# Attention units in another order, and inverse softmax sums spread over rows by way of HBM instead of by products with ones

## The chip, the cores and the metric

The kernel runs on the 8 cores of one Trainium2 chip and does one inference step of a small hybrid decoder. The cores don't share the work evenly: each has a role. Core 0 computes the last 128 of the 1024 prompt tokens, for which it needs keys, values and recurrent states of all 1024; cores 2, 7 and 4 do the other parts of the prompt on shorter prefixes (896, 768 and 512 tokens), cores 1, 5 and 6 the sample batches, core 3 is idle. The metric is the device time in microseconds (us) of the slowest core, the median of several runs. Each core has five engines with a queue of their own: TensorE (PE), VectorE (DVE), ScalarE (ACT), GpSimd (POOL) and SyncE (SP), which issues most of the DMA transfers.

## What is computed

Of the reference only the attention of the prompt in layer 0 matters here: 8 heads, queries and keys of 96 elements, values of 64, causal, and the result multiplied by the gate of its branch.

```python
def prompt_attention(q, k, v):
    ...
    def blk(args):
        qi, bi = args
        s = jnp.einsum('bqhd,bkhd->bhqk', qi, k, preferred_element_type=F32)
        qpos = bi * qb_size + jnp.arange(qb_size)
        s = jnp.where(kpos[None, :] <= qpos[:, None], s, -jnp.inf)
        p = jax.nn.softmax(s, axis=-1)
        return jnp.einsum('bhqk,bkhd->bqhd', p.astype(v.dtype), v)
...
    o_b = attend(q, k, v).reshape(B, T, MLA_VW) * jax.nn.silu(g_b)
    y = jnp.concatenate([o_a, o_b], axis=-1) @ w_out
```

## The kernel before

On core 0 the layers run one after another as stages with a barrier between them: input projection and linear attention, the heads' queries and keys (`mla_heads`), the attention (`prompt_attention`), the output projection (`finish_even`), and the recurrent layer. The change is inside `prompt_attention`.

The 1024 query rows are 8 tiles of 128 (tile i sees i + 1 blocks of 128 keys). A *unit* (i, h) is as many heads of a tile as fill two PSUM banks with scores: `HEADS` says 4 heads for tiles 0 and 1, 2 heads for tiles 2 and 3, 1 head for tiles 4 to 7. Units of several heads are called narrow here, those of one head wide. `attention_units` lists the 44 units in the order in which all engines take them: tile 6, 7, 5, 4, 3, 2, 1, 0, so 32 wide units and then 12 narrow ones. A *group* is what is weighed at once: one narrow unit, or two wide units (a pair of heads). There are 28 groups.

PE's loop issues at step n the scores of unit n + 1 (`score`, into one of two PSUM buffers `s`), the transposes of unit n's weights (`turn`, 128 x 128 blocks in parts of four), and the value products of groups that are due by `slots` (`value`): a narrow group all at the step after its unit, a pair half at the step after its second unit and half one step later. At the end of a group PE also multiplies a matrix of ones with a diagonal matrix of the inverse sums, so that the inverse sum of each query stands in every row of the head; these are the ones-products. The result of a group has one of two PSUM buffers `po`.

DVE at step n takes the maxima of unit n + 1 (mask added, reduced, negated), inverts the sums of unit n, copies every second part of the transposed weights out of PSUM, and weighs the groups whose value products ended at step n - 1: inverse sum times gate, then times the value product, into `big`. ACT does the exponentials of unit n with their sums and copies the other parts. POOL writes the diagonals (`att_diag`, one 128 x 128 product of the identity for each head) and, between two groups, splits one piece of the next stage's weights. SP loads the gates (`gbT`), two weight pieces and the eight pieces of `gx`, and then waits for them.

The waits between the engines are semaphores: `exped` lets PE transpose a unit, `scored` lets DVE take its maxima, `maxed` lets ACT start, `inverted` lets POOL write the diagonal, `spread` lets PE use it, `valued` lets DVE weigh, `weighed` gives `po` back to PE. In the listing, line numbers are those of the profile.

Of the kernel before, what the change touches and what calls it, by code (L numbers as in the profile page):

```python
# [10 lines left out]
ALU = mybir.AluOpType  # L11
# [4 lines left out]
P = 128  # L16
# [10 lines left out]
VW = HG * DV  # L27
# [945 lines left out]
def attention_units(tiles):  # L973

    order = [tiles - 2, tiles - 1] + list(reversed(range(tiles - 2)))
    return [(i, h) for i in order for h in range(0, HM, HEADS[i])]

# [237 lines left out]
def prompt_attention(c, d, big, QT, KT, VB, gbT, s, causal, mx, out_w):  # L1215
# [31 lines left out]
    with ExitStack() as ctx:  # L1247
# [3 lines left out]
        rden = c.sb(ctx, "att_rden", [P, TILES * HM])  # L1251
        diag = c.sb(ctx, "att_diag", [P, 2, 4, P])
        gr = c.sb(ctx, "att_gr", [P, 2, P])
        pt = [c.ps(ctx, f"att_pt{i}", [P, 4, P]) for i in range(2)]
# [3 lines left out]
        turned, kept_act, kept_dve = c.sem("p_turned"), c.sem("p_kept_act"), c.sem("p_kept_dve")  # L1258
        valued, weighed = c.sem("valued"), c.sem("weighed")

        def heads(n):
# [12 lines left out]
        with nc.Block() as block:  # L1274
            @block.sync
            def _(sp):
                sp.dma_start(gbT[:, :, :], d["gbT"][:, 0:SEQ].rearrange("(j p) n -> p j n", p=P)).then_inc(gates_in, 16)
                for k in range(len(out_w.raw)):
                    out_w.load(sp, k)
                for t in range(TILES):  # L1280
                    sp.dma_start(big[:, 0:4, cols(t)], d["gx"][t].rearrange("p (h n) -> p h n", n=P)).then_inc(gx_in, 16)
                sp.wait_ge(gx_in, 16 * TILES)

            @block.tensor
            def _(pe):
# [16 lines left out]
                def value(g, some, ends):  # L1302
                    i, h, _, of = groups[g]
                    out = po[g % 2]
                    for p, j in some:
                        for hh, w in enumerate(HALVES):
# [3 lines left out]
                            if (p, j) == (0, 0) and hh == 0:  # L1310
# [3 lines left out]
                                if g >= 2:  # L1314
                                    pe.wait_ge(weighed, g - 1)
                            mm = pe.matmul(out[w, p, :], VB[:, j, head * VD:(head + 1) * VD], prT[:, n % 4, b, :],  # L1316
                                           start=(j == 0), stop=(j == i), skip_group_check=True)
                    if ends:
                        pe.wait_ge(spread, g + 1)
                        for p in range(groups[g][2] // 2):  # L1320
                            for hh, w in enumerate(HALVES):
                                mm = pe.matmul(out[w, 2 + p, :], c.ones[:, 0:VD], diag[:, g % 2, 2 * p + hh, :],
                                               start=True, stop=True, skip_group_check=True)
                        mm.then_inc(valued, 1)
# [12 lines left out]
            def _(pool):  # L1337
                for g, (i, h, heads_in, of) in enumerate(groups):
                    pool.wait_ge(inverted, of[-1] + 1)
                    if g >= 2:  # L1340
                        pool.wait_ge(valued, g - 1)
                    for e in range(heads_in):
                        m = i * HM + h + e
                        last = pool.tensor_scalar(diag[:, g % 2, e, :], c.ident[:, :], rden[:, m:m + 1], None, ALU.mult)  # L1344
                    last.then_inc(spread, 1)

# [28 lines left out]
            def _(dve):  # L1375
# [7 lines left out]
                def weigh(g):  # L1383
# [4 lines left out]
                    dve.wait_ge(valued, g + 1)  # L1388
                    if g:
                        dve.wait_ge(weighed, g)  # L1390
                    step(dve, dve.tensor_tensor(gr[:, 0:pairs, :], po[g % 2][:, 2:2 + pairs, :], gbT[:, at, cols(i)], ALU.mult))
                    dve.tensor_tensor(big[:, 4 + h // 2:4 + h // 2 + pairs, cols(i)], po[g % 2][:, 0:pairs, :],  # L1392
                                      gr[:, 0:pairs, :], ALU.mult).then_inc(weighed, 1)

# [2340 lines left out]
def scratch(tok):  # L3735
    return {"ga": (tok, VW), "cqk": (tok, QL + KVL), "gbT": (VW, tok), "x_mid": (tok, DM),
            "gx": (tok // P, P, VW)}

# [47 lines left out]
```

## Time and profile before

| | |
|---|---|
| runs (us) | 840.32, 843.7, 883.2; median 843.7 |
| profiled execution (us) | 842.93 |
| span of core 0 in it (us) | 841.1 |
| spans of cores 2, 7, 1, 5, 6, 4, 3 (us) | 756.9, 726.8, 638.6, 631.2, 629.6, 580.3, 31.8 |
| mean granted PE clock of core 0 | 0.978 |
| busy share of core 0: PE, DVE, ACT, POOL | 93%, 58%, 49%, 23% |
| attention on core 0 (us from the span's start) | 387.9 (first scores) to 550.7 (last weighing) |

The profile is of one execution on the slowest core. Times of rows are in us from the span's start. A row of the timeline merges consecutive instructions of one kind; PE's matmuls are pipelined and their ends are modelled, so the distance from the start of one row to the start of the next tells more than the length of a row. In f32 PE runs every product in several passes, each of which is a record of its own. A bracket at a row's end is the idle time of the engine before it and who ended that.

### The profile page before, as it was taken

The numbers are of one execution on the slowest core, as the hardware profiler recorded it, in microseconds if no ns is written. First come the engines' busy times: TensorE is split into PE (matmuls) and PEld (weight loads), VectorE is DVE, ScalarE is ACT, GpSimd is POOL, SyncE is SP. The second block draws the span as 40 slices with busy tenths as digits, with TensorE's granted clock in tenths as the row PEclk, the third lists the DMA queues.
The fourth block names the chain that finished last, engine by engine and source line by source line (L and its number), as shares of the span: only waits on it lengthen the run. The fifth ranks groups of instructions, "written<-read, shape, count | busy, mean of one in ns | idle before, by whom it ended". The sixth has DMA issues, their size and how long they took to land. (4 is left out here: it accounts for less than half of the span.)

```text
span 841.1 us, 11552 instructions; the slowest of 8 cores (31.8 to 841.1 us)
## 1 busy us (share of the span) xinstructions
PE 783.6 (93%) x4444; PEld 620.6 (74%) x4444; DVE 491.7 (58%) x768; ACT 411.9 (49%) x652; POOL 191.2 (23%) x195
## 2 busy tenths in 40 slices
PE   4999999998999868997999998879999899998996
PEld 3878899776777767985666766758888688887872
DVE  5441212266455546997666665763334588999882
ACT  4541124575111344666444553542323458898890
POOL 2510000000222111433113222512000345656000
PEclk9999999999999988999999999989999999999999
DMA  8942223113122371001600000055221751231140
GB/s 285 311 69 58 58 75 110 67 38 117 61 76 85 121 226 49 15 13 49 203 2 1 1 2 1 1 182 169 101 78 48 204 136 50 72 80 51 50 177 29
DMA packets 69009, 74.02 MB, mean 88 GB/s; under 512 B 5442, under 2 KB 53714, under 8 KB 68946
## 3 DMA queue, kind: packets, MB, share of 16 engines
q1 hardware_dynamic: 64050, 66.32, 26.6%
q10 hardware_dynamic: 4896, 6.89, 2.3%
q8 instruction: 36, 0.59, 0.3%
q14 instruction: 27, 0.22, 0.1%
HBM read 58.23 MB, written 14.96 MB: 87 GB/s over the span
## 5 line engine op out<-in xcount | busy, mean ns | idle before, releaser
L786 PE MATMUL l_pz<-l_w_even_high,l_x_even_high 128*128 128x512 f32 (+2 forms) x256 | 95.8, 374 | 13.7 <-DVE l_w_even_low L197 12.6
L2815 PE MATMUL l_rg_u<-l_x_odd_high,l_rg_w_parts 128*128 128x512 f32 x320 | 103.4, 395 | 3.1 <-DVE l_x_odd_low L197 3.1
L786 PE MATMUL l_pz<-l_w_even_low,l_x_even_high 128*128 128x512 f32 (+2 forms) x256 | 93.2, 364 | 0.0
L786 PE MATMUL l_pz<-l_w_even_high,l_x_even_low 128*128 128x512 f32 (+2 forms) x256 | 92.8, 363 | 0.0
L989 PE MATMUL l_scores<-l_KT,l_QT 96*128 96x512 f32 (+3 forms) x192 | 74.5, 515 | 1.8 <-ACT l_KT L1141 1.8
L2815 PEld LDWEIGHTS l_rg_u<-l_x_odd_high,l_rg_w_parts 128*128 128x128 f32 x320 | 61.0, 191 | 16.9 <-DVE l_x_odd_low L197 3.7
L786 PEld LDWEIGHTS l_pz<-l_w_even_high,l_x_even_high 128*128 128x128 f32 x256 | 48.9, 191 | 23.8 <-DVE l_x_even_low L197 10.6
L1344 POOL TENSOR_SCALAR l_att_diag<-l_ident,l_att_rden 128x128 f32<-128x128 f32 x64 | 37.8, 605 | 118.5 <-DVE l_att_rden L1402 114.0
L2815 PE MATMUL l_rg_u<-l_x_odd_low,l_rg_w_parts 128*128 128x512 f32 x160 | 63.3, 395 | 0.0
L1363 ACT ACTIVATE l_pr<-l_scores,l_score_maxima 128x896 f32<-128x896 f32 (+7 forms) x64 | 47.0, 739 | 20.8 <-DVE l_score_maxima L1000 20.0
L197 DVE TENSOR_TENSOR l_w_even_low<-l_w_even,l_w_even_high 128x512 fp32r<-128x512 f32 (+2 forms) x40 | 23.4, 618 | 55.5 <-ACT l_w_even_high L192 55.5
L786 PEld LDWEIGHTS l_pz<-l_w_even_high,l_x_even_low 128*128 128x128 f32 x256 | 49.1, 192 | 6.2
L3425 DVE SCALAR_TENSOR_TENSOR l_rg_xc<-l_up,l_rg_vecs,l_rg_xc 128x1024 f32<-128x1024 f32 x30 | 49.8, 1661 | 6.6 <-ACT l_rg_cb L3334 5.6
L786 PEld LDWEIGHTS l_pz<-l_w_even_low,l_x_even_high 128*128 128x128 f32 x256 | 49.2, 192 | 5.4
L989 PEld LDWEIGHTS l_scores<-l_KT,l_QT 96*128 96x128 f32 x192 | 32.4, 191 | 28.1 <-issue 26.7
L1372 ACT ACTIVATE l_prT<-l_att_pt 128x512 f32<-128x512 f32 x43 | 25.7, 599 | 53.8 <-PE l_att_pt L1299 53.8
L192 ACT ACTIVATE l_w_even_high<-l_w_even 128x512 fp32r<-128x512 f32 (+2 forms) x40 | 21.7, 570 | 57.2 <-PE l_pz L766 34.8
L1299 PEld LDWEIGHTS l_att_pt<-l_ident,l_pr 128*128 128x128 f32 x288 | 33.7, 142 | 18.9 <-ACT l_pr L1363 11.4
L999 DVE TENSOR_REDUCE l_score_maxima<-l_scores 128x1 f32<-128x896 f32 (+7 forms) x44 | 45.3, 1030 | 1.5
L1299 PE MATMUL l_att_pt<-l_ident,l_pr 128*128 128x128 f32 x288 | 39.8, 277 | 5.7 <-ACT l_pr L1363 5.7
L1316 PE MATMUL l_att_po<-l_prT,l_VB 128*64 128x128 f32 x576 | 41.1, 280 | 3.1 <-DVE l_big L1392 3.1
L998 DVE TENSOR_TENSOR l_scores<-l_scores,l_causal 128x128 f32<-128x128 f32 (+2 forms) x44 | 15.8, 360 | 46.3 <-PE l_scores L989 46.1
(288 smaller groups left out, 1772.6 us busy)
## 6 DMA issues: line engine op xcount, KB each, us to landing
l_w_even<-in_w_in_even SPq DMA_DIRECT2D x24, 256.0 KB, 3.2
l_out_w_raw<-in_w_out_even SPq DMA_DIRECT2D x8, 512.0 KB, 5.4
l_out_res<-in_x_p SPq DMA_DIRECT2D x8, 512.0 KB, 4.8
mid_l_x_mid<-l_out_y SPq DMA_DIRECT2D x8, 512.0 KB, 2.9
l_out_w_raw<-in_w_in_odd SPq DMA_DIRECT2D x7, 512.0 KB, 4.6
l_qm<-in_x_p SPq DMA_DIRECT2D x6, 512.0 KB, 9.5
l_out_w_late<-in_w_out_odd SPq DMA_DIRECT2D x3, 1024.0 KB, 7.2
l_x_even_low_space<-mid_l_cqk SPq DMA_DIRECT2D x8, 320.0 KB, 5.5
```

What stands on the lines that cost most here:

```text
L192: return act.activation(high, whole, ACT.Copy)
L197: return dve.tensor_tensor(low, whole, high.bitcast(F32), ALU.subtract)
L786: mm = pe.matmul(z[:, 0, 0:n], x[:, k, i * P:(i + 1) * P], w[:, m % PARTS, 0:n], start=(k == 0 and part == 0), stop=(k == KC - 1 and part ...
L989: mm = pe.matmul(scores_of(ps, i)[:, e, a:a + w], QT[:, h + e, i * P:(i + 1) * P], KT[:, h + e, a:a + w], start=True, stop=True)
L999: c.dve_steps(dve, dve.tensor_reduce(mx[:, at], scores, X, ALU.max))
L1299: mm = pe.transpose(pt[at % 2][:, b - lo, :], pr[:, n % 2, b * P:(b + 1) * P], c.ident[:, :])
L1316: mm = pe.matmul(out[w, p, :], VB[:, j, head * VD:(head + 1) * VD], prT[:, n % 4, b, :], start=(j == 0), stop=(j == i), skip_group_check=True)
L1344: last = pool.tensor_scalar(diag[:, g % 2, e, :], c.ident[:, :], rden[:, m:m + 1], None, ALU.mult)
L1363: ex = act.activation(pr[:, n % 2, e * L:(e + 1) * L], heads(n)[:, e, :], ACT.Exp, bias=mx[:, m:m + 1], accum_out=den[:, m:m + 1])
L1372: act.activation(prT[:, n % 4, lo:hi, :], pt[at % 2][:, 0:hi - lo, :], ACT.Copy).then_inc(kept_act, 1)
L2815: mm = pe.matmul(out, w[:, k, :], x[:, k, ts], start=(k == 0 and part == 0), stop=(k == KC - 1 and part == 2))
L3425: last = dve.scalar_tensor_tensor(out=out_, in0=up[:, k:k + SEQ], scalar=vecs[:, n, k:k + 1], in1=out_, op0=ALU.mult, op1=ALU.add)
```

## The change

The list of units gets another order: the eight units of tile 6 first, then twelve times one narrow unit and a pair of wide ones (narrow: tiles 0, 1, 2, 3 upwards; wide: 7, 5, 4). All groups but the last two lose the ones-products and the diagonals. For them SP writes the inverse sums of a group to a new scratch tensor in HBM (`mid_l_rden`, one row of 128 for each head), waits until they have landed, and reads each row back into 64 partitions at once, into `att_gate_over_sum` (four buffers); POOL multiplies that with the gates, and DVE's weighing is one multiplication that waits for POOL's product. The last two groups keep the diagonals and the ones-products. Cores 2 and 7 get the same with fewer tiles; core 4, which has narrow tiles alone, takes tile 2, then 0, 1 and 3.

On PE of core 0, before the change, at the border of tile 4 (the last wide units) to tile 3 (names: `scores` one of two score buffers, `att_pt` transposed weights, `att_po` value products, `x` counts):

```order
L989 MATMUL l_scores1<-l_KT,l_QT 128x512
L989 MATMUL l_scores1<-l_KT,l_QT 128x128
L1299 MATMUL l_att_pt0<-l_ident,l_pr 128x128 x4
L1299 MATMUL l_att_pt1<-l_ident,l_pr 128x128
L1316 MATMUL l_att_po0<-l_prT,l_VB 64x128 x4
L989 MATMUL l_scores0<-l_KT,l_QT 128x512 x2
L1299 MATMUL l_att_pt0<-l_ident,l_pr 128x128 x4
L1299 MATMUL l_att_pt1<-l_ident,l_pr 128x128
L1316 MATMUL l_att_po0<-l_prT,l_VB 64x128 x6
L1322 MATMUL l_att_po0<-l_att_diag,l_ones 64x128 x2
L989 MATMUL l_scores1<-l_KT,l_QT 128x512 x2
```

Here every step has a score, the transposes of the unit before, and value products. After the change tile 3 stands between pairs of tile 4; in the same notation, from the step of a pair's first unit on:

```order
L1354 MATMUL l_att_po1<-l_prT,l_VB 64x128 x6
L1354 MATMUL l_att_po0<-l_prT,l_VB 64x128 x8
L1000 MATMUL l_scores1<-l_KT,l_QT 128x512 x2
L1337 MATMUL l_att_pt0<-l_ident,l_pr 128x128 x4
L1337 MATMUL l_att_pt1<-l_ident,l_pr 128x128
L1000 MATMUL l_scores0<-l_KT,l_QT 128x512
L1000 MATMUL l_scores0<-l_KT,l_QT 128x128
L1337 MATMUL l_att_pt0<-l_ident,l_pr 128x128 x4
L1337 MATMUL l_att_pt1<-l_ident,l_pr 128x128 x4
L1354 MATMUL l_att_po1<-l_prT,l_VB 64x128 x4
```

The value products of the pair before and of the narrow group now stand in one step, the next step (narrow score, transposes of the pair's second unit) has none, and the narrow unit's transposes follow directly on a score of 640 columns; the ones-products are gone.

SP's queue of core 0 in this stage before the change (`big` from `gx` is the last load, then the stage's end):

```order
L1275 UNCONDITIONAL_BRANCH
L1277 DMA l_gbT<-mid_l_gbT 128x4x1024
L2786 DMA l_out0_w_raw<-in_w_out_even 128x1024 x2
L1281 DMA l_big<-mid_l_gx 128x4x128 x8
L1274 UNCONDITIONAL_BRANCH
```

and after it, with the first group's way out (`rden`) and back; 25 more such groups follow:

```order
L1293 UNCONDITIONAL_BRANCH
L1295 DMA l_gbT<-mid_l_gbT 128x4x1024
L2830 DMA l_out0_w_raw<-in_w_out_even 128x1024 x2
L1299 DMA l_big<-mid_l_gx 128x4x128 x8
L1316 DMA mid_l_rden<-l_att_rden 128x2x1
L1308 DMA l_att_gate_over_sum<-mid_l_rden 64x128 x2
```

The write of the first group's inverse sums has its place behind all eight loads of `gx`, and its two reads behind the write.

The diff:

```diff
--- before.py
+++ after.py
@@ -972,8 +972,19 @@
 
 def attention_units(tiles):
 
-    order = [tiles - 2, tiles - 1] + list(reversed(range(tiles - 2)))
-    return [(i, h) for i in order for h in range(0, HM, HEADS[i])]
+    def of(some):
+        return [(i, h) for i in some for h in range(0, HM, HEADS[i])]
+
+    wide = [i for i in (tiles - 1, *reversed(range(tiles - 2))) if HEADS[i] == 1]
+    if not wide:
+        return of([tiles - 2, *range(tiles - 2), tiles - 1])
+    narrow = of(i for i in range(tiles) if HEADS[i] > 1)
+    pairs, units, placed = of(wide), of([tiles - 2]), 0
+    for n in range(0, len(pairs), 2):
+        until = -(-len(narrow) * (n + 2) // len(pairs))
+        units += narrow[placed:until] + pairs[n:n + 2]
+        placed = until
+    return units
 
 
 def scores_of(ps, i):
@@ -1249,14 +1260,21 @@
         prT = c.sb(ctx, "prT", [P, 4, 8, P])
         den = c.sb(ctx, "den", [P, TILES * HM])
         rden = c.sb(ctx, "att_rden", [P, TILES * HM])
-        diag = c.sb(ctx, "att_diag", [P, 2, 4, P])
-        gr = c.sb(ctx, "att_gr", [P, 2, P])
+        diag = c.sb(ctx, "att_diag", [P, 2, 2, P])
+        gr = c.sb(ctx, "att_gate_over_sum", [P, 4, 2, P])
         pt = [c.ps(ctx, f"att_pt{i}", [P, 4, P]) for i in range(2)]
         po = [c.ps(ctx, f"att_po{i}", [P, 4, P]) for i in range(2)]
         gates_in, gx_in = c.sem("att_gates_in"), c.sem("gx_in")
         scored, maxed, exped, inverted, spread = (c.sem("att_" + n) for n in ("scored", "maxed", "exped", "inverted", "spread"))
         turned, kept_act, kept_dve = c.sem("p_turned"), c.sem("p_kept_act"), c.sem("p_kept_dve")
         valued, weighed = c.sem("valued"), c.sem("weighed")
+        rden_out, gr_in = ([c.sem(f"att_{what}{i}") for i in range(k)] for what, k in (("rden_out", 2), ("gr_in", 4)))
+        G = len(groups)
+
+        def by_pe(g):
+
+            return g >= G - 2
+
 
         def heads(n):
             return scores_of(s[n % 2], units[n][0])
@@ -1279,6 +1297,26 @@
                     out_w.load(sp, k)
                 for t in range(TILES):
                     sp.dma_start(big[:, 0:4, cols(t)], d["gx"][t].rearrange("p (h n) -> p h n", n=P)).then_inc(gx_in, 16)
+
+                def spread_out(g):
+                    i, h, heads_in, _ = groups[g]
+                    m = i * HM + h
+                    sp.wait_ge(rden_out[g % 2], 16 * (g // 2 + 1))
+                    if g >= 4:
+                        sp.wait_ge(weighed, g - 3)
+                    for hh, w in enumerate(HALVES):
+                        sp.dma_start(gr[w, g % 4, 0:heads_in // 2, :],
+                                     d["rden"][m + hh:m + heads_in:2, :].unsqueeze(0).broadcast_to([64, heads_in // 2, P]))\
+                          .then_inc(gr_in[g % 4], 16)
+
+                for g, (i, h, heads_in, of) in enumerate(groups):
+                    if not by_pe(g):
+                        m = i * HM + h
+                        sp.wait_ge(inverted, of[-1] + 1)
+                        sp.dma_start(d["rden"][m:m + heads_in, :].rearrange("m p -> p m"), rden[:, m:m + heads_in],
+                                     allow_slow_non_contiguous=True)\
+                          .then_inc(rden_out[g % 2], 16)
+                        spread_out(g)
                 sp.wait_ge(gx_in, 16 * TILES)
 
             @block.tensor
@@ -1315,12 +1353,12 @@
                                     pe.wait_ge(weighed, g - 1)
                             mm = pe.matmul(out[w, p, :], VB[:, j, head * VD:(head + 1) * VD], prT[:, n % 4, b, :],
                                            start=(j == 0), stop=(j == i), skip_group_check=True)
+                    if ends and by_pe(g):
+                        pe.wait_ge(spread, g + 1)
+                        for hh, w in enumerate(HALVES):
+                            mm = pe.matmul(out[w, 2, :], c.ones[:, 0:VD], diag[:, g % 2, hh, :],
+                                           start=True, stop=True, skip_group_check=True)
                     if ends:
-                        pe.wait_ge(spread, g + 1)
-                        for p in range(groups[g][2] // 2):
-                            for hh, w in enumerate(HALVES):
-                                mm = pe.matmul(out[w, 2 + p, :], c.ones[:, 0:VD], diag[:, g % 2, 2 * p + hh, :],
-                                               start=True, stop=True, skip_group_check=True)
                         mm.then_inc(valued, 1)
 
 
@@ -1336,13 +1374,18 @@
             @block.gpsimd
             def _(pool):
                 for g, (i, h, heads_in, of) in enumerate(groups):
-                    pool.wait_ge(inverted, of[-1] + 1)
-                    if g >= 2:
-                        pool.wait_ge(valued, g - 1)
-                    for e in range(heads_in):
-                        m = i * HM + h + e
-                        last = pool.tensor_scalar(diag[:, g % 2, e, :], c.ident[:, :], rden[:, m:m + 1], None, ALU.mult)
-                    last.then_inc(spread, 1)
+                    if by_pe(g):
+                        pool.wait_ge(inverted, of[-1] + 1)
+                        for e in range(heads_in):
+                            m = i * HM + h + e
+                            last = pool.tensor_scalar(diag[:, g % 2, e, :], c.ident[:, :], rden[:, m:m + 1], None, ALU.mult)
+                        last.then_inc(spread, 1)
+                    else:
+                        at = slice(h // 2, h // 2 + heads_in // 2)
+                        pool.wait_ge(gates_in, 16)
+                        pool.wait_ge(gr_in[g % 4], 32 * (g // 4 + 1))
+                        pool.tensor_tensor(gr[:, g % 4, 0:heads_in // 2, :], gr[:, g % 4, 0:heads_in // 2, :], gbT[:, at, cols(i)],
+                                           ALU.mult).then_inc(spread, 1)
 
                     if g in split_at:
                         k = split_at.index(g)
@@ -1386,11 +1429,12 @@
                     at = slice(h // 2, h // 2 + pairs)
                     dve.wait_ge(gates_in, 16)
                     dve.wait_ge(valued, g + 1)
-                    if g:
-                        dve.wait_ge(weighed, g)
-                    step(dve, dve.tensor_tensor(gr[:, 0:pairs, :], po[g % 2][:, 2:2 + pairs, :], gbT[:, at, cols(i)], ALU.mult))
+                    dve.wait_ge(spread, g + 1)
+                    if by_pe(g):
+                        dve.wait_ge(weighed, g - 3)
+                        step(dve, dve.tensor_tensor(gr[:, g % 4, 0:pairs, :], po[g % 2][:, 2:2 + pairs, :], gbT[:, at, cols(i)], ALU.mult))
                     dve.tensor_tensor(big[:, 4 + h // 2:4 + h // 2 + pairs, cols(i)], po[g % 2][:, 0:pairs, :],
-                                      gr[:, 0:pairs, :], ALU.mult).then_inc(weighed, 1)
+                                      gr[:, g % 4, 0:pairs, :], ALU.mult).then_inc(weighed, 1)
 
 
                 dve.sem_inc(maxed, 2)
@@ -3734,7 +3778,7 @@
 
 def scratch(tok):
     return {"ga": (tok, VW), "cqk": (tok, QL + KVL), "gbT": (VW, tok), "x_mid": (tok, DM),
-            "gx": (tok // P, P, VW)}
+            "gx": (tok // P, P, VW), "rden": (tok // P * HM, P)}
 
 
 def kernel(**inputs):
```

## Rows read from the trace of the kernel before

**Rows 1.** Windows: busy us (x instructions) by engine, PEclk, DMA share, GB/s.

```profile
390.00:400.00 10.00, 6.85 (x40) 4.57 (x39) 6.28 (x13) 5.21 (x8) 0.00 (x0) 1.00 0.38 121
...
510.00:520.00 10.00, 7.62 (x58) 5.33 (x56) 5.80 (x15) 3.88 (x10) 2.37 (x4) 0.83 0.00 0
```

**Rows 2.** Timeline of PE, tile 7: start, us, instructions merged.

```profile
427.55 1.09 PE L1316 MATMUL l_att_po<-l_prT,l_VB 128*64 128x128 f32 x16
...
428.79 1.98 PE L989 MATMUL l_scores<-l_KT,l_QT 96*128 96x512 f32 x4
430.61 1.04 PE L1299 MATMUL l_att_pt<-l_ident,l_pr 128*128 128x128 f32 x8
431.58 1.09 PE L1316 MATMUL l_att_po<-l_prT,l_VB 128*64 128x128 f32 x16
432.60 1.98 PE L989 MATMUL l_scores<-l_KT,l_QT 96*128 96x512 f32 x4
```

**Rows 3.** Waits from 500 to 552 us: total us, times, longest.

```profile
PE l_att_po L1316 <- DVE l_big L1392: 3.1, 2, 2.4
...
PE l_att_pt L1299 <- ACT l_pr L1363: 2.4, 3, 1.4
...
PE l_att_po L1322 <- POOL l_att_diag L1344: 0.2, 1, 0.2
```

**Rows 4.** Timeline of PE, two tile-2 scores and what follows them.

```profile
513.97 2.81 PE L989 MATMUL l_scores<-l_KT,l_QT 96*128 96x384 f32 x4
516.57 1.52 PE L1299 MATMUL l_att_pt<-l_ident,l_pr 128*128 128x128 f32 x8
...
519.26 1.56 PE L989 MATMUL l_scores<-l_KT,l_QT 96*128 96x384 f32 x4
520.65 0.82 PE L1299 MATMUL l_att_pt<-l_ident,l_pr 128*128 128x128 f32 x6
```

**Rows 5.** Timelines of PE and its weight loads around narrow units.

```profile
497.24 0.71 PE L1299 MATMUL l_att_pt<-l_ident,l_pr 128*128 128x128 f32 x5
...
500.87 1.09 PE L1299 MATMUL l_att_pt<-l_ident,l_pr 128*128 128x128 f32 x8
...
523.80 0.82 PEld L1299 LDWEIGHTS l_att_pt<-l_ident,l_pr 128*128 128x128 f32 x6 [0.22 <-ACT l_pr L1363]
...
530.86 0.82 PE L1299 MATMUL l_att_pt<-l_ident,l_pr 128*128 128x128 f32 x6
...
535.24 1.09 PE L1299 MATMUL l_att_pt<-l_ident,l_pr 128*128 128x128 f32 x8 [0.61 <-ACT l_pr L1363]
...
542.32 0.60 PE L1299 MATMUL l_att_pt<-l_ident,l_pr 128*128 128x128 f32 x4
...
545.75 0.66 PE L1299 MATMUL l_att_pt<-l_ident,l_pr 128*128 128x128 f32 x4 [1.36 <-ACT l_pr L1363]
```

**Rows 6.** Timeline of PE, a unit of tile 4.

```profile
487.58 1.35 PE L989 MATMUL l_scores<-l_KT,l_QT 96*128 96x512 f32 x4
488.76 0.71 PE L1299 MATMUL l_att_pt<-l_ident,l_pr 128*128 128x128 f32 x5
489.41 0.66 PE L1316 MATMUL l_att_po<-l_prT,l_VB 128*64 128x128 f32 x8
```

**Rows 7.** SP's queue at the stage's start, its wait, and DVE's timeline.

```profile
396.43 12.21 SPq L1281 DMA_DIRECT2D l_big<-mid_l_gx  x8
...
SPq L1274 <- DMA l_big<-mid_l_gx: 5.3, 1, 5.3
...
412.06 0.30 DVE L998 TENSOR_TENSOR l_scores<-l_scores,l_causal 128x128 f32<-128x128 f32 x1 [0.62 <-PE l_scores L989]
```

**Rows 8.** DMA issues (KB each, us to landing), and GpSimd's group.

```profile
out_l_kr_p<-l_kr SPq DMA_DIRECT2D x1, 128.0 KB, 4.2
...
out_l_rg_h<-l_rg_hs SPq DMA_DIRECT2D x1, 5.0 KB, 1.4
...
L1344 POOL TENSOR_SCALAR l_att_diag<-l_ident,l_att_rden 128x128 f32<-128x128 f32 x64 | 37.8, 605 | 118.5 <-DVE l_att_rden L1402 114.0
```

## The prediction

> **What bounds the kernel now.** I read first the spans of the eight cores and the page of core 0, since core 0 (841.1 us) ends 84 us after the next core and sets the time alone. Then the busy time by windows over the attention stage (387.9 to 550.7 us), which is the only stage of core 0 that the change touches; then the timeline of TensorE (PE) in it, the waits, and the DMA issues.
>
> In the wide part of the stage (tiles 6, 7, 5, 4, one head to a unit) PE is the bound: its rows follow each other with no wait, score, transposes, value products, the ones-products on every second unit, next score [rows 2]. In the part with the narrow units, the last 50 us, PE waits 2.4 us for the exponentials, 3.1 us for a weighing (one wait of 2.4 us, the other 0.7 us at the very end) and 0.2 us for the diagonals: 5.7 us [rows 3]. The long one, at 510.4 us, also costs clock: the window from 510 to 520 us has a granted clock of 0.83, so PE stood at the lower of its two levels (1.2 of 2.4 GHz) for some of it [rows 1]. The score unit after it took 2.60 us where the next one of the same shape took 1.39, and eight transposes were busy 1.52 us where they take 1.04 at the upper level [rows 2, 4]: 1.2 + 0.5 = 1.7 us.
>
> **The change, part by part.** The sum is made against the profiled execution's own 842.93 us (span 841.1, the rest lies around it), 0.8 below the median of 843.7.
>
> 1. Ones-products. A step with them lasts 1.24 us from the first value product to the next score (427.55 to 428.79), one without them 1.02 (431.58 to 432.60) [rows 2]: 0.22 us for two heads. There are 32 such pairs of heads and two remain (the last two groups), so 30 x 0.22 = 6.6 us leave a path on which PE has no slack. Bounds: the same from the busy time of their row, 0.39 us of overlapping records for each pair, would be 11.7; I take the difference of the starts, since that is what the next score waits for. Sum: -6.6.
>
> 2. The old narrow tail. Its waits belong to narrow units standing in a row and to the two groups that end in one step at the border; they go with the order: -5.7, and the lost clock, -1.7. Sum: -7.4.
>
> 3. The new place of the narrow units. This is the term that decides. In the loop PE issues, at step n, the score of unit n+1, then the transposes of unit n, then value products. A unit's own transposes can start only when DVE has its maxima and ACT its exponentials. I call the time from the end of its score to that point its reach. It is read where PE had to wait for it or nearly so: tile 3, 497.24 to 500.87 = 3.63 us; tile 2, 520.65 to 523.80 = 3.15; tile 1, 530.86 to 535.24 = 4.38; tile 0, 542.32 to 545.75 = 3.43 [rows 4, 5]. In that time PE does what stands between: transposes of the unit before, value products, score of the unit after. Today that is long enough, or nearly. In the new order a narrow unit follows the second unit of a pair, and the order of the new kernel shows that this step has no value products at all: the pair's own come one and two steps later. So the cover is only the transposes of one wide unit and the score of the next: with tile 7 0.97 + 1.82 = 2.79 us [rows 2]; with tile 5 six transposes (three quarters of 0.97) and a score of 768 columns like that of a tile-2 unit, 0.73 + 1.39 = 2.12 [rows 2, 4]; with tile 4 0.65 + 1.18 = 1.83 [rows 6].
> What is missing becomes a wait of PE before the narrow unit's transposes. The first narrow unit still has value products of tile 6 behind it: 0. The second of tile 0: 3.43 - 2.79 = 0.64. Two of tile 1: 2 x 1.59 = 3.18. Tile 2: 3.15 - (0.97 + 1.39) = 0.79 for the first, 3 x 1.03 for the rest. Tile 3: 3.63 - (0.73 + 1.18) = 1.72, then 3 x 1.80. Sum: +14.8. The other two steps of a trio have more cover than before (value products of two groups, and the narrow score), but PE cannot spend it later. Bounds: 0 if DVE and ACT got to the narrow unit's score sooner than they do today, which nothing in their queues does; 14.8 if not.
>
> 4. The start. The inverse sums now go out and back over SP's queue, and SP issues them after its eight loads of gx. SP's issue of those lasts from 396.43 for 12.21 us, to 408.64, and it then waits 5.3 us for them to land, 413.9 [rows 7]. The first small write stands behind them in the same queue. I let it land with them at 414; the two spreading reads, at 0.3 us an issue and 1.4 us as the nearest small transfer takes, by 416.2; GpSimd's product, priced like its 605 ns for a diagonal, by 416.8 [rows 8]. DVE today has finished its first weighing before 411.5 and takes up the next maxima at 412.06 after 0.62 us of idling [rows 7]. DVE runs its instructions in order, so the maxima of unit 6 stand behind that weighing: they start at about 417.1, 5 us late, and PE, which needs them for the transposes of unit 6 and has no other work by then, stops for about 5 us. Bounds: 0.5 if the small write overtakes the loads (out by 410.1, back by 412.5), 10 if each transfer takes the 4.2 us of the row on kr [rows 8]. Sum: +5.0. A wait of 2.4 us was followed by 1.7 us of lost clock (above); one of this length I let cost the same, though the 3.15 us in which PE was idle between 390 and 400 us cost none (granted clock 1.00) [rows 1]: +1.7.
>
> 5. Later round trips, hidden. A narrow group's sum is inverted as its transposes start, and DVE wants the product two steps on. In the tile-4 stretch that is 0.97 + 0.5 (four value calls) + 1.18 + 0.65 + 1.6 (14 calls) + 1.82 of PE work and 2 us of maxima, about 8.7 us; a pair has a whole trio of steps. The trip is two transfers, two issues and a product, some 1.4 + 2.1 + 0.6, and SP's turn: 4.5 to 5. Cost 0; with that cover gone it would be paid at every narrow group. SP's waits hold up nothing else: nothing is queued behind them but the stage's own end. DVE's second multiplication (0.3 us a group) moves to GpSimd, off the path on either engine.
> The trace prices a write of many small pieces at 1.4 us (128 pieces of 40 bytes) [rows 8]. The Trainium skill's page "DMA: Bandwidth & Descriptors" speaks against this write: by its section "Rules for kernel authors" a strided last dimension becomes one descriptor for each element, here 256 for two heads, and by "Measured" a packet takes 10.5 ns, so that the write would take 2.7 us, an estimate by that page. By it the sum would be 1.3 us higher at the start and the same elsewhere.
>
> 6. The end. The stage now ends with two wide units of tile 4. PE waits once for their copied weights, which I price as the 0.7 us of the wait at the end of today's tail, and about 0.5 because the last two diagonals stand behind a product on GpSimd that waits for a round trip: +1.2 (0 to 3).
>
> Sum: -6.6 - 7.4 + 14.8 + 5.0 + 1.7 + 1.2 = +8.7, so 842.9 + 8.7 = 851.6 us.
>
> **The rivals.**
> A. The waits of part 3 do not come, because DVE and ACT, relieved by the removed multiplication and by the mixing, run ahead. For it: DVE is busy only 5.8 of 10 us in the tail window [rows 1]. Against it: the reach of 3.63 us at 497.24 was measured behind a wide unit, with both engines idle for it. Then the removals stand alone with the end: 842.9 - 6.6 - 7.4 + 1.2 = 830; with the late start 835.
> B. Slower: the round trip outlasts its cover. Place: DVE's weighing of each narrow group, in front of the next maxima. It decides from the point where two transfers, issues and product exceed 8.7 us, so at about 3.8 us a transfer; kr's 4.2 us would be over it, the 1.4 us row is far under it [rows 8]. At 5 us each trip is some 11.5 us, 2 to 3 us too long for 12 groups, of which PE feels about 2: 24 us more, 875.
> C. PE's clock falls to its lower level after most of the eleven new waits, 1.7 us each, 11 x 1.7 = 19 more: 870. For it: the wait of 2.4 us. Against it: the new ones are 0.6 to 1.8 us, and the idle stretch of [rows 1] at 390 kept its clock.
>
> **How the numbers follow.** The forecast has a chance of 0.6 (843 to 860 as the start and the end vary), A 0.2, B 0.08, C 0.08, the rest anything else. The range that leaves out no more than 2 in 10 reaches half into A and most of the way to C: 834 to 868. A measurement of this kernel can tell about 2% from no change, 17 us. Faster by more needs under 827, below all of A's sum: 0.05. Slower by more needs over 861: B, C and the upper edge of the forecast, 0.17. Within: 0.78.
>
> **What would show it.** In the changed kernel's profile: PE waits on the exponentials before narrow transposes, eleven of 0.6 to 1.8 us, none before wide ones; one long wait near 415 us and the clock behind it; value products followed by a score 1.02 us after they start; DVE waiting for the spread product in the first group only; small writes landing in 1.4 to 2.7 us. The prediction is wrong if the reach of a narrow unit is shorter between wide ones, if the first write is not held behind the loads, or if a trip takes over 8 us.

## The result, and the profile after

The changed kernel takes 973.25 us (970.24 to 974.57, four runs), the kernel before on the same chip 843.87 (840.32 to 883.2): a ratio of 1.155, with a 95% interval of 1.153 to 1.158 (the run of 883.2 was in a slower state of the chip that any kernel meets at times, and the ratio leaves it out). 851.6 was forecast, in a range of 834 to 868. The change costs 129 us, and all of it lies in the attention stage: from core 0's first score to its last product it lasted from 387.88 to 549.70 us, 161.8 us, and lasts from 387.55 to 679.86 now, 292.3 us.

The first view to read is the waits of SP's queue. SP's line L1308 issues the two spreading reads of a group, and before them waits for the group's small write (L1316) to land (total us, times, longest):

```profile
SPq L1308 <- DMA mid_l_rden<-l_att_rden: 206.2, 26, 9.4
```

The DMA issues of the stage tell why (count, KB each, median us to landing). The write of two heads' sums, 256 pieces of 4 bytes, takes 8.6 us, where 1.4 was assumed after the write of 5 KB in [rows 8]; that of four heads, with twice the pieces, takes the same 8.6:

```profile
l_att_gate_over_sum<-mid_l_rden SPq DMA_DIRECT2D x44, 32.0 KB, 3.6
l_att_gate_over_sum<-mid_l_rden SPq DMA_DIRECT2D x8, 64.0 KB, 3.4
mid_l_rden<-l_att_rden SPq DMA_DIRECT2D x22, 1.0 KB, 8.6
mid_l_rden<-l_att_rden SPq DMA_DIRECT2D x4, 2.0 KB, 8.6
```

SP's timeline shows what becomes of that: write, some 8 us of nothing, two reads, next write. Its first line answers to [rows 7].

```profile
396.12 12.46 SPq L1299 DMA_DIRECT2D l_big<-mid_l_gx  x8
408.62 0.82 SPq L1316 DMA_DIRECT2D mid_l_rden<-l_att_rden  x1
416.60 1.13 SPq L1308 DMA_DIRECT2D l_att_gate_over_sum<-mid_l_rden  x2
417.78 0.59 SPq L1316 DMA_DIRECT2D mid_l_rden<-l_att_rden  x1
...
496.43 0.59 SPq L1316 DMA_DIRECT2D mid_l_rden<-l_att_rden  x1
505.25 1.10 SPq L1308 DMA_DIRECT2D l_att_gate_over_sum<-mid_l_rden  x2
506.40 0.59 SPq L1316 DMA_DIRECT2D mid_l_rden<-l_att_rden  x1
515.30 1.25 SPq L1308 DMA_DIRECT2D l_att_gate_over_sum<-mid_l_rden  x2
516.59 0.59 SPq L1316 DMA_DIRECT2D mid_l_rden<-l_att_rden  x1
```

The first of the 26 writes is issued at 408.6 us, the last at 661.3: 252.7 / 25 = 10.1 us for a group. The whole stage before lasted 162 us for its 28 groups, 5.8 for each. SP hardly ever waits for a sum to write: it is always late.

On the engines it looks like this. GpSimd (POOL) gets a spread sum, multiplies, DVE weighs, and only then DVE goes on to the next maxima:

```profile
499.79 0.72 POOL L1387 TENSOR_TENSOR l_att_gate_over_sum<-l_att_gate_over_sum,l_gbT 128x256 f32<-128x256 f32 x1 [6.60 <-DMA l_att_gate_over_sum<-mid_l_rden]
...
500.65 0.43 DVE L1436 TENSOR_TENSOR l_big<-l_att_po,l_att_gate_over_sum 128x256 f32<-128x256 f32 x1 [6.58 <-POOL l_att_gate_over_sum L1387]
...
502.64 0.17 DVE L1446 RECIPROCAL l_att_rden<-l_den 128x4 f32<-128x4 f32 x1
...
519.99 0.43 DVE L1436 TENSOR_TENSOR l_big<-l_att_po,l_att_gate_over_sum 128x256 f32<-128x256 f32 x1 [6.43 <-POOL l_att_gate_over_sum L1387]
...
521.72 0.16 DVE L1446 RECIPROCAL l_att_rden<-l_den 128x2 f32<-128x2 f32 x1
```

The inverse taken at 502.64 is a narrow unit's. It waits for SP's turn until 506.40, is out at 515.3, back and multiplied by 519.9, weighed at 519.99; the next narrow unit's inverse follows at 521.72. So there are two rings here, SP's (two groups for a trio of units, one narrow and two wide: 496.43 to 516.59 = 20.2 us) and that of inverse, trip, weighing, next inverse (19.1 us), about equally long. PE stands at the end of it, with the first row where [rows 3] had 2.4 us in three waits (and 5.7 over the stage):

```profile
PE l_att_pt L1337 <- ACT l_pr L1406: 98.3, 27, 14.2
PE l_att_po L1354 <- DVE l_big L1436: 5.7, 2, 5.0
...
PE l_att_po L1359 <- POOL l_att_diag L1381: 2.4, 1, 2.4
```

These are 106.4 us, 97.4 more than before (5.7 + 3.1 + 0.2), and the stage is 130.5 us longer. The other 33.1 us are longer rows of PE, which is the clock: over the whole stage (columns as in [rows 1]; the kernel before, then the changed one) PE is busy 33.1 us more with fewer instructions, at a granted clock of 0.76 in place of 0.99.

```profile
387.88:549.70 161.82, 152.46 (x1200) 104.77 (x1200) 106.80 (x280) 79.82 (x175) 42.51 (x67) 0.99 0.11 34
...
387.55:679.86 292.31, 185.51 (x1080) 126.61 (x1080) 99.38 (x254) 78.41 (x175) 19.91 (x33) 0.76 0.17 25
```

A stretch of 60 us in the middle shows the same 0.76; PE was at the lower of its two levels (1.2 of 2.4 GHz) for about half of it:

```profile
507.00:567.00 60.00, 34.53 (x218) 24.27 (x216) 18.26 (x51) 14.26 (x32) 2.99 (x6) 0.76 0.12 8
```

Before, the two stretches of 60 us up to 550 us had 1.00 and 0.97:

```profile
430.00:490.00 60.00, 60.00 (x484) 41.36 (x482) 39.56 (x110) 29.71 (x55) 14.01 (x20) 1.00 0.01 1
490.00:550.00 60.00, 53.99 (x457) 38.51 (x455) 39.64 (x106) 28.66 (x85) 21.20 (x36) 0.97 0.00 1
```

### The profile page after: what moved, and what is told of

It reads as the page before. It is cut to its first block and busy times, and to the rows that moved or that the text cites. A ratio compares the mean times of both kernels' runs of the same rounds, so it can differ in the third digit from the quotient of the medians.

```text
span 968.0 us, 11353 instructions; the slowest of 8 cores (32.3 to 968.0 us)
## 1 busy us (share of the span) xinstructions
PE 815.1 (84%) x4324; PEld 642.6 (66%) x4324; DVE 484.1 (50%) x742; ACT 410.1 (42%) x652; POOL 169.6 (18%) x161
## 5 line engine op out<-in xcount | busy, mean ns | idle before, releaser
L1337 PE MATMUL l_att_pt<-l_ident,l_pr 128*128 128x128 f32 x288 | 50.8, 327 | 98.3 <-ACT l_pr L1406 98.3
L1337 PEld LDWEIGHTS l_att_pt<-l_ident,l_pr 128*128 128x128 f32 x288 | 39.7, 166 | 117.7 <-ACT l_pr L1406 111.6
L1000 PE MATMUL l_scores<-l_KT,l_QT 96*128 96x512 f32 (+3 forms) x192 | 82.1, 559 | 1.8 <-ACT l_KT L1152 1.8
L1436 DVE TENSOR_TENSOR l_big<-l_att_po,l_att_gate_over_sum 128x128 f32<-128x128 f32 (+1 forms) x28 | 8.6, 306 | 121.5 <-POOL l_att_gate_over_sum L1387 121.4
L786 PEld LDWEIGHTS l_pz<-l_w_even_high,l_x_even_high 128*128 128x128 f32 x256 | 49.5, 194 | 24.1 <-DVE l_x_even_low L197 11.1
L1354 PE MATMUL l_att_po<-l_prT,l_VB 128*64 128x128 f32 x576 | 58.4, 374 | 5.7 <-DVE l_big L1436 5.7
L1387 POOL TENSOR_TENSOR l_att_gate_over_sum<-l_att_gate_over_sum,l_gbT 128x128 f32<-128x128 f32 (+1 forms) x26 | 12.9, 495 | 267.9 <-DMA l_att_gate_over_sum<-mid_l_rden 267.9
L1354 PEld LDWEIGHTS l_att_po<-l_prT,l_VB 128*64 128x64 f32 x576 | 48.7, 196 | 13.9 <-issue 12.2
L1000 PEld LDWEIGHTS l_scores<-l_KT,l_QT 96*128 96x128 f32 x192 | 36.4, 215 | 32.0 <-issue 30.5
```

Source lines behind the costliest of these rows:

```text
L786: mm = pe.matmul(z[:, 0, 0:n], x[:, k, i * P:(i + 1) * P], w[:, m % PARTS, 0:n], start=(k == 0 and part == 0), stop=(k == KC - 1 and part ...
L1000: mm = pe.matmul(scores_of(ps, i)[:, e, a:a + w], QT[:, h + e, i * P:(i + 1) * P], KT[:, h + e, a:a + w], start=True, stop=True)
L1337: mm = pe.transpose(pt[at % 2][:, b - lo, :], pr[:, n % 2, b * P:(b + 1) * P], c.ident[:, :])
```

## The experiments

Two questions: which part of the change makes the loss, and by which ring. The theory at the outset was that SP's chain, slow because each write lands late, is a rate that sets the stage's length; the rivals were the new order of units, and the length of a single trip (rival B of the prediction).

**The order alone** (`attention_units` of the changed kernel put into the kernel before).

```diff
-    order = [tiles - 2, tiles - 1] + list(reversed(range(tiles - 2)))
-    return [(i, h) for i in order for h in range(0, HM, HEADS[i])]
+    narrow = of(i for i in range(tiles) if HEADS[i] > 1)
...
+        units += narrow[placed:until] + pairs[n:n + 2]
```

> The kernel before with the new order of units alone: the ones-products and the second multiplication stay, no sum goes through HBM. Theory (the way through HBM makes the loss, the order only what part 3 of the prediction gave it): old tail -7.4, new waits before narrow transposes +14.8, end about +0.7, so about 852 us, with eleven waits of TensorE of 0.6 to 1.8 us. Rival A of the prediction (the waits of part 3 do not come): about 837. Rival that the order makes the loss: over 900.

Measured: 856.09 us (852.73 to 857.04) against 841.26, ratio 1.0185 (1.0163 to 1.0207); the profiled execution's stage lasts 172.9 us, 11.1 longer than before. PE's timeline has the waits of part 3, one before each narrow unit's transposes, with the idle time in brackets; six of them:

```profile
435.60 0.66 PE L1310 MATMUL l_att_pt<-l_ident,l_pr 128*128 128x128 f32 x4 [0.66 <-ACT l_pr L1374]
448.55 1.09 PE L1310 MATMUL l_att_pt<-l_ident,l_pr 128*128 128x128 f32 x8 [1.62 <-ACT l_pr L1374]
...
474.09 0.88 PE L1310 MATMUL l_att_pt<-l_ident,l_pr 128*128 128x128 f32 x6 [0.82 <-ACT l_pr L1374]
484.89 0.88 PE L1310 MATMUL l_att_pt<-l_ident,l_pr 128*128 128x128 f32 x6 [1.04 <-ACT l_pr L1374]
...
516.40 1.09 PE L1310 MATMUL l_att_pt<-l_ident,l_pr 128*128 128x128 f32 x8 [1.73 <-ACT l_pr L1374]
529.25 1.09 PE L1310 MATMUL l_att_pt<-l_ident,l_pr 128*128 128x128 f32 x8 [1.84 <-ACT l_pr L1374]
```

Forecast were 0.64, 1.59, 0.79, 1.03, 1.72 and 1.80. All eleven are there, 15.1 us in sum (14.8 forecast). So the order makes a tenth of the loss, and rival A is out.

**The way alone** (the changed kernel with the old order; the last two groups then hold four heads each, and their diagonals share one buffer).

> The changed kernel with the old order of units: all groups but the last two still send their sums through HBM, 26 groups as before. Theory (SyncE handles one group after another, some 10 us each, and that chain sets the stage's length whatever the order of units): 26 x 10 = 260 us from the first write, so 955 to 990 us. Rival (a trip is too long only for the short cover that the new order leaves to narrow units): the wide groups are free again and 12 narrow groups pay a few us each, 860 to 890. Rival that the order makes the loss: 835 to 845.

Measured: 973.89 us, ratio 1.158 (1.155 to 1.161): the whole loss, whatever the order. The wide groups, with their longer cover, are not free, so a single trip against its cover is not the measure.

```profile
SPq L1297 <- DMA mid_l_rden<-l_att_rden: 213.1, 26, 9.8
```

**The place of the pieces in HBM** (each 4-byte piece 512 bytes from the next). The waits and queues stay as they are, but the reads fetch rows of the same size from the gates' array, so that the sums do not reach GpSimd and the output is not the attention. These reads land in 2.5 us, those of the changed kernel in 3.6.

```diff
-                        sp.dma_start(d["rden"][m:m + heads_in, :].rearrange("m p -> p m"), rden[:, m:m + heads_in],
+                        sp.dma_start(d["rden"][m:m + heads_in, :, 0].rearrange("m p -> p m"), rden[:, m:m + heads_in],
...
-            "gx": (tok // P, P, VW), "rden": (tok // P * HM, P)}
+            "gx": (tok // P, P, VW), "rden": (tok // P * HM, P, P)}
```

> The changed kernel with each 4-byte piece of a write put 512 bytes from the next one in HBM, in place of side by side; the reads take rows of the same size from another array, so the sums that reach GpSimd are other data and the output is not the attention. Theory (pieces of 4 bytes that share a stretch of HBM wait for one another): the write lands in 1.4 to 2.7 us, SyncE needs some 5 us for a group, less than the 6 us that the rest takes for one, and the kernel takes 848 to 860 us. Rival (it is the number and the smallness of the pieces, not their place): the write lands in 8 to 9 us as now, 965 to 980 us.

Measured: 851.43 us (851.23 to 851.64), ratio 1.0126 (1.010 to 1.015). The same number of pieces of the same size now lands in a fifth of the time:

```profile
mid_l_rden<-l_att_rden SPq DMA_DIRECT2D x22, 1.0 KB, 1.7
mid_l_rden<-l_att_rden SPq DMA_DIRECT2D x4, 2.0 KB, 2.1
```

SP now waits longer for sums to write than for landings:

```profile
SPq L1316 <- DVE l_att_rden L1446: 60.3, 17, 6.6
SPq L1308 <- DMA mid_l_rden<-l_att_rden: 38.8, 26, 4.6
```

Against the kernel before on its own chip the loss is 10 us in place of 129, and the time is the forecast one. With the number and the size of the pieces unchanged, their place alone makes the write quick or slow; that the other reads are not the reason, the next run shows. The late start is still there. PE's first long wait is at 419.74, and the transposes behind it take 1.76 us in place of 0.98:

```profile
419.74 1.76 PE L1337 MATMUL l_att_pt<-l_ident,l_pr 128*128 128x128 f32 x7 [5.34 <-ACT l_pr L1406]
```

**How near is too near** (the same, with the same other reads, and a spacing that changes from group to group; the kernel's time of 867.09 us in its one run is not read).

> As the run with pieces 512 bytes apart (rows of another array are read, so the output is not the attention), but from group to group the pieces lie 4, 8, 16, 32, 64 or 128 bytes apart, each spacing in an array of its own. Only the time from issue to landing of each array's writes is read, the kernel's time says nothing. Theory (pieces wait for one another in proportion to how many share a stretch of HBM): 8 to 9 us at 4 bytes, falling with the spacing, about half at 8, 2 us or less from 64 on. Rival (only pieces that touch one another are slow): 8 to 9 us at 4 bytes, 2 us or less from 8 on. Rival (the whole row of 512 bytes of one head is what is shared, however the pieces lie in it): 8 to 9 us at 4, 8 and 16 alike.

Measured, from the issues of the 26 writes taken one by one:

| bytes from piece to piece | writes | us to landing, median (least to most) |
|---|---|---|
| 4 | 5 | 8.7 (7.5 to 9.9) |
| 8 | 5 | 3.7 (3.2 to 5.5) |
| 16 | 4 | 2.8 (2.6 to 3.7) |
| 32 | 4 | 1.8 (1.5 to 2.4) |
| 64 | 4 | 2.1 (2.0 to 3.8) |
| 128 | 4 | 1.5 (1.5 to 1.5) |

At 4 bytes the write is as slow as in the changed kernel, although nothing reads that array here. The time falls with the spacing up to 32 bytes and then no more to speak of. That speaks against the whole row being what is shared (4, 8 and 16 would be alike) and against touching alone (8 would be quick). The first step, to under half, is larger than a mere share of neighbours would give; what the memory does with such pieces no run here shows. The Trainium skill's page "Collectives: The Full Stack", section "Rules for kernel authors", asks that the buffers of collectives be aligned to 32 bytes, which it says prevents a read-modify-write by the hardware. The last step of the table lies at that figure (1.8 us at 32 bytes from piece to piece against 2.8 at 16), but it is a spacing and not an alignment that was varied, and no run shows whether the cause is the same.

**One ring opened: SP's** (the writes go to ScalarE's queue, SP issues only reads).

```diff
+                    if n == of[-1] and not by_pe(g):
+                        m = i * HM + h
+                        act.wait_ge(inverted, n + 1)
+                        act.dma_start(d["rden"][m:m + heads_in, :].rearrange("m p -> p m"), rden[:, m:m + heads_in],
...
-                        sp.wait_ge(inverted, of[-1] + 1)
```

> The changed kernel with the small writes issued on ScalarE's queue, each behind the last copy of its group's last unit; SyncE issues only the reads, so that a group's write no longer waits for the landing of the write before it. Theory (one chain on SyncE is the rate): writes overlap, each still lands in about 8 us, a trip is some 15 us, and what is left is the trip against a cover of 9 us at 12 narrow groups and 13 us at pairs: 885 to 930 us. Rival (the DMA engines themselves can't do more than one such write in 9 us): writes land ever later, 960 to 975 us.

Measured: 950.6 us (947.68 to 953.52), ratio 1.131 (1.125 to 1.136). This fits neither expectation: SP's turn was worth only 23 us (the stage lasts 268.9 us in place of 292.3). What holds the kernel is the other ring, seen in one trio here (ScalarE's issue, GpSimd's product, DVE's rows):

```profile
539.85 0.15 DVE L1448 RECIPROCAL l_att_rden<-l_den 128x2 f32<-128x2 f32 x1
...
540.03 0.37 ACTq L1416 DMA_DIRECT2D mid_l_rden<-l_att_rden  x1
...
557.22 0.45 POOL L1382 TENSOR_TENSOR l_att_gate_over_sum<-l_att_gate_over_sum,l_gbT 128x128 f32<-128x128 f32 x1 [8.31 <-DMA l_att_gate_over_sum<-mid_l_rden]
...
557.80 0.29 DVE L1438 TENSOR_TENSOR l_big<-l_att_po,l_att_gate_over_sum 128x128 f32<-128x128 f32 x1 [8.48 <-POOL l_att_gate_over_sum L1382]
...
559.40 0.15 DVE L1448 RECIPROCAL l_att_rden<-l_den 128x2 f32<-128x2 f32 x1
```

From inverse to inverse 19.6 us, 17.2 of them from the write's issue to the product. The write took at most 7.9 us of these: SP issues its two reads at 547.98. They landed 7.1 and 8.6 us after their issue, where the median in this run is 3.9, while the next group's write was under way (issued at 547.13, 9.6 us). Whether that write is what held them up was not tested. Over the stage the writes landed as slowly as before; the longest, the second of the stage at 415.54, stood beside the loads of `gx`:

```profile
DMA to landing us min/median/max: 6.5/8.5/13.2
```

**The other ring opened: DVE's** (DVE weighs with the gate alone, GpSimd multiplies when the sum is there; SP as in the changed kernel).

```diff
-                    dve.wait_ge(spread, g + 1)
+                    once = dve.tensor_tensor(part, po[g % 2][:, 0:pairs, :], gbT[:, at, cols(i)], ALU.mult)
...
+                        pool.wait_ge(weighed, g - 1)
+                        pool.wait_ge(gr_in[(g - 2) % 4], 32 * ((g - 2) // 4 + 1))
+                        pool.tensor_tensor(part, part, gr[:, (g - 2) % 4, 0:heads_in // 2, :], ALU.mult).then_inc(scaled, 1)
```

> The changed kernel in its order, but VectorE weighs with the gate alone at once and GpSimd multiplies by the spread sum when it has come; SyncE still handles one group after the other (write, wait for its landing, reads). So only VectorE's wait is gone, as in the run with the writes on ScalarE's queue only SyncE's turn was gone. Theory (SyncE's chain by itself is a rate of 9.5 to 10.2 us for a group): 26 groups from 408 us on last to 655 to 673, and the kernel takes 945 to 970 us, with TensorE idle at the end of the stage in one long wait in place of many. Rival (the loop from a narrow unit's inverse over the trip and VectorE's weighing to the next narrow inverse is the only lock): 845 to 870.

Measured: 974.61 us (972.48 to 976.74), ratio 1.160 (1.153 to 1.166), a little over the expected range since a group took 10.5 us (writes from 410.0 to 673.0). PE runs through the stage with the waits of the new order (18.1 us in 13 waits for exponentials, as with the order alone) and then stands before the last ones-products in one long wait:

```profile
667.65 0.70 PE L1359 MATMUL l_att_po<-l_att_diag,l_ones 128*64 128x128 f32 x4 [116.54 <-POOL l_att_diag L1381]
```

So either ring by itself keeps the loss, or nearly: opening one shows the other.

**Both opened, in either order of units.** GpSimd scales four groups later, SP reads a group back only after the write two groups on, and the last six groups keep the ones-products. The writes stay side by side. First with the old order:

```diff
+                for g in range(H + 2):
+                    if g < H:
...
+                        sp.wait_ge(inverted, of[-1] + 1)
...
+                    if g >= 2:
+                        spread_out(g - 2)
```

> The kernel before with its order; 22 of its 28 groups send their sums through HBM, side by side as in the changed kernel, but nothing on the path waits for them: VectorE weighs with the gate alone at once, GpSimd multiplies the result by the spread sum four groups later, and SyncE issues a group's reads only after the write two groups on. The last six groups keep the ones-products. Theory (the slow write costs only because one chain on SyncE and VectorE's wait made it the rate): writes still land in 8 to 9 us, no engine of the path waits for them, 22 pairs of heads x 0.22 = 4.8 us are gained, 836 to 840 us, ratio 0.994. Rival (the writes in flight slow the other transfers or one another so that GpSimd falls behind): 850 us or more.

Measured: 838.60 us (835.98 to 845.08, ten runs) against 842.22, ratio 0.997 (0.994 to 0.9997): at most a little faster than the kernel before, and the fastest here. The stage lasts 157.6 us, 4.2 less than before (4.8 expected). The writes are as slow as ever, and SP's longest row is now the wait for sums to write:

```profile
mid_l_rden<-l_att_rden SPq DMA_DIRECT2D x22, 1.0 KB, 8.4
...
SPq L1302 <- DVE l_att_rden L1436: 64.7, 19, 6.1
...
SPq L1293 <- DMA mid_l_rden<-l_att_rden: 2.5, 1, 2.5
```

With the new order:

> The changed kernel's order of units with the late scaling (VectorE weighs at once, GpSimd scales four groups later, SyncE reads a group back two writes later; the last six groups by ones-products). Both locks are gone while the small writes stay slow. Theory: what is left is the order's cost (+14.8 in the run with the order alone) less the gain of the late scaling in the old order (-3.6): about 853, 848 to 858 us, writes still landing in 8 to 9 us. Rival (the slow writes cost in this order in some other way): over 870.

Measured: 856.31 us (852.34 to 860.28), ratio 1.019 (1.008 to 1.030); the stage lasts 173.1 us, as with the order alone (172.9). The loss is gone and the order's cost is left. The gain of 4 us did not show here. PE's idle time in the stage is 24.5 us against 19.1 with the order alone, and most of the difference is one stall. PE's score at 464.68 comes 0.87 us late with no releaser in the view, ScalarE's copy at 465.61 after 5.46 us of idling, and then PE waits for the exponentials and is slow behind that (the same transposes take 1.09 us at the upper level):

```profile
468.53 1.97 PE L1335 MATMUL l_att_pt<-l_ident,l_pr 128*128 128x128 f32 x8 [3.26 <-ACT l_pr L1407]
```

What stalled PE and ScalarE there no view shows, and it is one execution.

**The way with quick writes in the old order.**

> The kernel before (old order of units) with the way through HBM, pieces 512 bytes apart, rows of another array read back, so the output is not the attention. It gives the way's own worth when the write lands quickly. By the prediction's terms: ones-products -6.6, start +5.0 and clock +1.7, so 841 to 844 us with the kernel before at 841 to 844, a ratio within 0.5% of 1. By the difference between the two runs in the new order (851.4 with the quick way, 856.1 with ones-products): -4.7, so about 837, ratio 0.994.

Measured: 851.79 us (848.13 to 853.19), ratio 1.011 (1.006 to 1.015): slower than either estimate. The late start is there (5.28 us at 421.56). The rest is at the end: PE waits for the diagonals of the last two groups, which in this kernel share one buffer and stand behind a product of a round trip on GpSimd:

```profile
PE l_att_po L1349 <- POOL l_att_diag L1372: 5.5, 2, 3.8
```

These two terms, 5.3 and 5.5 with clock behind both, more than use up the ones-products' 6.2 (28 pairs). So the figure of -4.7 that I had taken from two runs in the new order does not hold as the way's worth.

## Why the prediction was wrong

The step that failed is part 5, "Later round trips, hidden", with its price of 1.4 us for the write and its sentence that SP's waits hold up nothing else. Of the prediction's own signs of being wrong the last came true, a trip of over 8 us: the write alone takes 8.6.

- **The price.** The row it was taken from [rows 8] writes pieces of 40 bytes; the change writes pieces of 4 bytes side by side: 8.6 us. The reads, priced at 1.4 us like the write, took 3.6. The estimate by the Trainium skill's page "DMA: Bandwidth & Descriptors" (sections "Rules for kernel authors" and "Measured"; 2.7 us, from the count of pieces and a figure for transfers from HBM to SBUF) missed as well: the same count took 8.6 us dense and 1.7 us apart, and twice the count the same 8.6. Neither a row nor a rule that counts pieces could carry this price. The row on kr, 4.2 us, was not an upper bound either.
- **What is queued.** Behind SP's wait stood the next group's write. In the run with pieces apart a group holds SP for 2.7 to 3.2 us from the write to the end of the reads' issue, and that hides behind the rest; with 8.6 it is 10.1 us against the 5.8 us that a group has. A chain on one queue has to be compared with the rate at which work comes, not with the cover of one trip.
- **Rival B** had the right condition, a transfer of over 3.8 us, and a chance of 0.08, but the wrong price: it charged each narrow group the few us by which its trip outlasts the cover (875 us). It left out that a late weighing holds up the next inverse, which holds up the next trip, and that wide groups pass through SP too. DVE waits 121.4 us for GpSimd's products, 16 times, where the prediction had it wait in the first group only. The clock's part (0.76 in the middle of the stage) came on top. Rival C's clock loss came about as part of that, not by part 3's waits: with the order alone, which has these waits, the stage's granted clock is 0.97.

What held, as the run with pieces apart shows by taking only this cost away (851.43 us):

- **Part 1.** In the late-scaling kernel in the old order each step of tile 7 goes from value products to the next score in 1.02 or 1.03 us (430.08 to 431.10, 433.89 to 434.92), and its stage gained 4.2 us for 22 pairs of heads, 4.8 by the forecast's 0.22. The bound of 0.39 from overlapping records would have been 8.6.
- **Parts 2, 3 and 6.** The order was forecast at -7.4 + 14.8 + 1.2 = +8.6; its run's stage is 11.1 us longer. The eleven waits agree to 0.04 us each, and all PE waits together are 10.1 us more than before (19.1 against 9.0) where these terms had 9.8 (14.8 + 0.7 - 5.7). What did not come is the 1.7 us of clock to be won back: the granted clock is 0.89, 0.94, 1.00 and 0.83 in the four windows of 10 us from 510 to 550. With the way through HBM the end costs 2.8 us of waits (2.0 for the diagonals, 0.8 for a weighing), inside part 6's 0 to 3 but over its 1.2.
- **Part 4.** With the quick write PE waits 5.34 us at the start (5.0 forecast) and loses clock behind it (1.7 forecast; 0.83 granted from 410 to 430 us). In the changed kernel itself the wait is 7.56 us.

With quick writes the way was forecast at -6.6 + 6.7 = +0.1 on top of the order; the two stages differ by +0.8 (173.7 against 172.9), though by the medians (851.4 against 856.1) the way gains 4.7. In the old order the way with quick writes costs 9.6 us, and 5.5 of it are waits for the diagonals that share a buffer there. The hit of 851.6 on 851.4 is in part luck of that size.

## What to carry to other kernels

When a change adds a round trip, ask first what the queue can carry: time from issue to landing, times the groups, if one queue waits for each, against the length of the stage. Ask then whether the waiting engine's next step feeds the next trip; such a ring turns a latency into a rate. Both go away if the consumer does what it can without the late value and applies it later, and if the queue has more than one trip under way: here the same slow writes then cost nothing.

## What the hardware showed that was not expected

A write of 4-byte pieces side by side in HBM lands in 8.6 us, for 256 as for 512 pieces; 8 bytes apart in 3.7, 16 in 2.8, from 32 on in 1.5 to 2.1, while 40-byte pieces side by side took 1.4. The 256 pieces are rows of two heads, the 512 rows of four: twice as many rows take no longer, so the count alone does not set the time. How the pieces of a row hold each other up no run takes apart.
